# The index scores' eight weighted heads added by TensorE through diagonals instead of by VectorE

## The diff under test

ScalarE makes, beside each rectified head, a 128 x 128 diagonal of the queries' weights for that head (the identity scaled per partition by `IW`), in two buffers that lie in the not yet written `SCO` of the block. TensorE multiplies the diagonal by the rectified head and adds the eight products up in PSUM bank 4, one step behind the products of the heads. VectorE copies the sum to `SCO` once per block. The projections are left with banks 0 to 3. ScalarE starts the index work only when VectorE has scaled `IW` (`shares`). A search may start one x step later. In the diff, `pe_proj1` is cut: all its calls go from `0, 5` to `0, 4` in the same way; new names are also entered in a table of shared semaphores.

```diff
@@ -3274,7 +3274,7 @@
                 return
             if b == "c" and done["c"] >= 8 and done["p"] < 7:
                 return
-            if b == "y" and done["x"] < 4 * (done["y"] // 9 + 1):
+            if b == "y" and done["x"] < min(4 * (done["y"] // 9 + 1) + 1, 12):
                 return
             out.append(b)
             done[b] += 1
@@ -3303,40 +3303,40 @@
 
     def pe_proj1(self):
         k, l, XH, XL = self.k, self.l, self.XH, self.XL
-        pe_opening(k, ("cu", l, 0), self.norm, XH, XL, 0, 5)
-        yield
-        pe_proj(k, ("cu", l, 2), XH, XL, 0, 5)
+        pe_opening(k, ("cu", l, 0), self.norm, XH, XL, 0, 4)
+        yield
+        pe_proj(k, ("cu", l, 2), XH, XL, 0, 4)
...
@@ -3563,8 +3563,23 @@
 
 
 
+    def scale(self, i, h):
+        n = h % 2
+        return self.SCO[i][:, 128 * n:128 * n + 128]
+
     def pe_index(self):
         k, pe, at, l = self.k, self.k.pe, self.k.at, self.l
+        sums = {}
+
+        def weighed(i, u):
+            nk = 128 * (i + 1)
+            if u == 0:
+                sums[i] = k.open(4, 5, "weighed", l, i)
+            for h in (2 * u, 2 * u + 1):
+                pe.wait_ge(*at("scales", l, i, h))
+                pe.e.matmul(sums[i][:, 0:nk], self.scale(i, h), self.RL[h % 2][:, 0:nk], start=h == 0,
+                            stop=h == 7).then_inc(*pe.up("weighed", l, i, h))
+
         for i in range(1, 4):
             nk = 128 * (i + 1)
             for h in range(8):
@@ -3575,20 +3590,30 @@
                 pe.e.matmul(o[:, 0:nk], self.IQ[r:r + 32, h // 4, 128 * i:128 * i + 128], self.IK[r:r + 32, 0:nk],
                             start=True, stop=True).then_inc(*pe.up("ix", l, i, h))
                 if h % 2:
+                    if h > 1:
+                        weighed(i, h // 2 - 1)
+                    elif i > 1:
+                        weighed(i - 1, 3)
+                    if (i, h) == (3, 7):
+                        weighed(3, 3)
                     yield
 
     def ac_index(self):
         k, ac, at, l = self.k, self.k.ac, self.k.at, self.l
+        a = ac.e.activation
+        ac.wait_ge(*at("shares", l))
         for i in range(1, 4):
             nk = 128 * (i + 1)
             for h in range(8):
                 ac.wait_ge(*at("ix", l, i, h))
                 n = 8 * i + h - 8
                 if n >= 2:
-                    ac.wait_ge(*at("sc", l, 1 + (n - 2) // 8, (n - 2) % 8))
-                ac.e.activation(self.RL[h % 2][:, 0:nk], k.got("ix", l, i, h)[:, 0:nk], ACT.Relu,
-                                scale=32.0 ** -0.5).then_inc(*ac.free(("ix", l, i, h)))
+                    ac.wait_ge(*at("weighed", l, 1 + (n - 2) // 8, (n - 2) % 8))
+                a(self.RL[h % 2][:, 0:nk], k.got("ix", l, i, h)[:, 0:nk], ACT.Relu,
+                  scale=32.0 ** -0.5).then_inc(*ac.free(("ix", l, i, h)))
                 ac.note("rl", l, i, h)
+                a(self.scale(i, h), k.ident[:, :], ACT.Copy,
+                  scale=self.IW[:, i, h:h + 1]).then_inc(*ac.up("scales", l, i, h))
                 if h % 2:
                     yield
 
@@ -3604,22 +3629,21 @@
         k, ve, v, at, l = self.k, self.k.ve, self.k.ve.e, self.k.at, self.l
         MR = self.MR
         ve.wait_ge(*at("tkd", "iw", l))
-        v.tensor_scalar(self.IW, self.IW, 8.0 ** -0.5, None, ALU.mult).then_inc(*ve.up())
+        v.tensor_scalar(self.IW, self.IW, 8.0 ** -0.5, None, ALU.mult).then_inc(*ve.up("shares", l))
         v.tensor_copy(self.IDR[:, 0, :], k.ident[:, :])
         ve.after().tensor_copy(MR[0], k.CM[:, 384:512]).then_inc(*ve.up("m", l, 0))
+        def copy(i):
+            ve.wait_ge(*at("weighed", l, i, 7))
+            v.tensor_copy(self.SCO[i], k.got("weighed", l, i)[:, 0:128 * i + 128]).then_inc(*ve.free(("weighed", l, i)))
+            ve.note("sc", l, i, 7)
+
         for i in range(1, 4):
-            nk = 128 * (i + 1)
-            s = self.SCO[i]
-            for h in range(8):
-                wc = self.IW[:, i, h:h + 1]
-                x = self.RL[h % 2][:, 0:nk]
-                ve.wait_ge(*at("rl", l, i, h))
-                if h == 0:
-                    v.tensor_scalar(s, x, wc, None, ALU.mult).then_inc(*ve.up("sc", l, i, h))
-                else:
-                    ve.after().scalar_tensor_tensor(s, x, wc, s, ALU.mult, ALU.add).then_inc(*ve.up("sc", l, i, h))
-                if h % 2:
-                    yield
+            for u in range(4):
+                if u == 0 and i > 1:
+                    copy(i - 1)
+                if (i, u) == (3, 3):
+                    copy(3)
+                yield
 
     def ve_search(self):
         k, ve, v, at, l = self.k, self.k.ve, self.k.ve.e, self.k.at, self.l
```

More of the change, by code:

```diff
@@ L54 @@
                          "bsq", "bhv", "bhs"),
-          "quarters": ("m1", "n5", "n7", "m2", "n6", "m3", "n4", "sxh", "syh", "szh", "swh", "sxl", "syl", "szl", "swl", "s4", "t", "u2", "silu1", "silu2",
-                       "traw", "thi", "tlo"),
+          "quarters": ("shares", "m1", "n5", "n7", "m2", "n6", "m3", "n4", "sxh", "syh", "szh", "swh", "sxl", "syl", "szl", "swl", "s4", "t", "u2", "silu1", "silu2",
+                       "traw", "thi", "tlo", "weighed", "scales"),
           "operands": ("qn", "kn", "kT", "xM", "xTM", "xMT", "xHM", "xLM", "kv0", "SI", "dt", "mag", "gsub", "gexp", "gg",
@@ L3305, in pe_proj1 @@
         k, l, XH, XL = self.k, self.l, self.XH, self.XL
-        pe_opening(k, ("cu", l, 0), self.norm, XH, XL, 0, 5)
+        pe_opening(k, ("cu", l, 0), self.norm, XH, XL, 0, 4)
         yield
-        pe_proj(k, ("cu", l, 2), XH, XL, 0, 5)
+        pe_proj(k, ("cu", l, 2), XH, XL, 0, 4)
         yield
         for m in range(2):
-            pe_proj(k, ("iq", l, m), XH, XL, 0, 5)
+            pe_proj(k, ("iq", l, m), XH, XL, 0, 4)
             yield
-        pe_proj(k, ("ik", l), XH, XL, 0, 5)
+        pe_proj(k, ("ik", l), XH, XL, 0, 4)
         self.pe_tokens("iw", 64, 8)
@@ L3316, in pe_proj1 @@
         for m in (1, 3):
-            pe_proj(k, ("cu", l, m), XH, XL, 0, 5)
+            pe_proj(k, ("cu", l, m), XH, XL, 0, 4)
             yield
-        pe_tok(k, ("aqk", l), 512, XH, XL, AT4, 0, 5)
+        pe_tok(k, ("aqk", l), 512, XH, XL, AT4, 0, 4)
         yield
-        pe_tok(k, ("av", l), 256, XH, XL, AT4, 0, 5)
+        pe_tok(k, ("av", l), 256, XH, XL, AT4, 0, 4)
         yield
         for m in range(2):
-            pe_proj(k, ("cq", l, m), XH, XL, 0, 5)
+            pe_proj(k, ("cq", l, m), XH, XL, 0, 4)
             yield
-        pe_proj(k, ("ckv", l), XH, XL, 0, 5)
+        pe_proj(k, ("ckv", l), XH, XL, 0, 4)
         yield
-        pe_proj(k, ("kpe", l), XH, XL, 0, 5)
+        pe_proj(k, ("kpe", l), XH, XL, 0, 4)
         self.pe_latents()
@@ L3331, in pe_proj1 @@
         yield
-        pe_proj(k, ("bg", l), XH, XL, 0, 5)
+        pe_proj(k, ("bg", l), XH, XL, 0, 4)
         yield
         for key in ("bv", "br"):
-            pe_tok(k, (key, l), 256, XH, XL, AT4, 0, 5)
+            pe_tok(k, (key, l), 256, XH, XL, AT4, 0, 4)
             yield
-        pe_proj(k, ("bq", l), XH, XL, 0, 5)
+        pe_proj(k, ("bq", l), XH, XL, 0, 4)
         yield
-        pe_proj(k, ("bk", l), XH, XL, 0, 5)
+        pe_proj(k, ("bk", l), XH, XL, 0, 4)
     def pe_latents(self):
```

## The computation

```python
# L = 512, IDX_HEADS = 8, IDX_DIM = 32, Q_BLOCK = 128, topk = min(256, L // 4) = 128
z = rmsnorm(x, mix_norm) @ w_in          # aq ak av iq ik iw bq bk bv bg br cu dcq dckv dkpe
w = iw.astype(f32) * (IDX_HEADS ** -0.5)
s = relu(einsum('bthd,bsd->bths', iqb, ik) * IDX_DIM ** -0.5)
score = einsum('bths,bth->bts', s, wb)   # eight rectified heads, weighed per query and added up
score = where(causal, score, -inf)
_, sel = top_k(score, topk)              # attention of the block runs over these keys alone
```

## Where the time went without the edit

| what | value |
|---|---|
| time, median of 3 | 3802.94 us (3800.92 to 3808.05) |
| profiled execution, own time | 3804.55 us |
| its span | 3803.3 us |
| TensorE matmuls busy | 3610.9 us, 95% of the span |
| VectorE busy | 2725.6 us, 72% |
| ScalarE busy | 1543.3 us, 41% |
| the chain that ended last | TensorE 78%, VectorE 8% |
| granted TensorE clock, mean | 0.959 |

### Profiler output for the unedited kernel

One profiled execution on the slowest core, in us unless ns is written; L12 is line 12 of the kernel. 1 busy time (PEld: TensorE's weight loads), 2 busy tenths in 40 slices (PEclk: granted clock), 3 DMA queues, 4 the chain that ended last, 5 costly groups with the idle time before them and its releaser, 6 DMA issues.

```text
span 3803.3 us, 54158 instructions
## 1 busy us (share of the span) xinstructions
PE 3610.9 (95%) x21058; PEld 3173.5 (83%) x21058; DVE 2725.6 (72%) x4630; ACT 1543.3 (41%) x2744; POOL 982.3 (26%) x970
## 2 busy tenths in 40 slices
PE   9879999999999999999999689999999999689999
PEld 7767899988888888899877568998899877468997
DVE  5645899988788888688367935873687378746863
ACT  3254333444333333444333334443444343344442
POOL 8510012211445545045000100550154000101530
PEclk9679999999999999999999899999999998799999
DMA  3003288899999999456322103653365221013652
GB/s 131 12 1 94 89 257 269 268 320 331 365 379 382 396 393 388 152 162 172 120 62 72 36 1 94 177 162 120 91 187 163 89 73 55 20 39 109 188 153 72
DMA packets 296767, 631.83 MB, mean 166 GB/s; under 512 B 22256, under 2 KB 161680, under 8 KB 296384
## 3 DMA queue, kind: packets, MB, share of 16 engines
q1 hardware_dynamic: 249184, 456.30, 35.1%
q0 software_dynamic: 47232, 171.99, 15.5%
q10 hardware_dynamic: 96, 0.08, 0.0%
HBM read 574.54 MB, written 53.74 MB: 165 GB/s over the span
## 4 chain that ended last, share of the span: by engine, by line
PE 78%; DVE 8%; DMA 2%; ACT 2%; issue 1%; POOL 0%; DVEq 0%; SPq 0%; ACTq 0%; POOLq 0%
PE ps L374 24%; PE ps L375 23%; PE ps L376 23%; DVE arena L3537 1%; PE ps L2070 1%; PE ps L3075 1%; DVE arena L3636 1%; PE ps L607 1%; DVE st L3634 1%; PE ps L3103 1%; PE ps L3078 1%; DVE wlast L365 1%; DMA wraw<-in_ut 1%; PE ps L3085 0%; PE ps L3575 0%
## 5 line engine op out<-in xcount | busy, mean ns | idle before, releaser
L374 PE MATMUL ps<-XH,wlast 128*128 128x256 f32 (+3 forms) x2032 | 673.3, 331 | 17.7 <-DVE XL L654 12.6
L375 PE MATMUL ps<-XL,wlast 128*128 128x256 f32 (+3 forms) x2032 | 658.6, 324 | 0.0
L376 PE MATMUL ps<-XH,wlast 128*128 128x256 f32 (+3 forms) x2032 | 658.2, 324 | 0.0
L365 DVE TENSOR_TENSOR wlast<-wraw,wlast 128x1024 fp32r<-128x1024 f32 x310 | 378.9, 1228 | 228.1 <-ACT wlast L355 227.2
L355 ACT ACTIVATE wlast<-wraw 128x1024 fp32r<-128x1024 f32 x310 | 325.9, 1057 | 289.9 <-PE ps L376 223.6
L374 PEld LDWEIGHTS ps<-XH,wlast 128*128 128x128 f32 x2032 | 390.6, 192 | 41.3 <-issue 20.7
L376 PEld LDWEIGHTS ps<-XH,wlast 128*128 128x128 f32 x2032 | 390.0, 192 | 16.0
L375 PEld LDWEIGHTS ps<-XL,wlast 128*128 128x128 f32 x2032 | 390.8, 192 | 14.8
L365 DVE TENSOR_TENSOR wtwo<-wraw,wtwo 128x1024 fp32r<-128x1024 f32 x164 | 200.7, 1226 | 188.6 <-ACT wtwo L355 188.5
L2155 POOL DMA_INDIRECT arena<-in_u,arena x128 | 149.1, 1165 | 586.4 <-DVE arena L2256 431.8
L2155 POOL DMA_INDIRECT arena<-in_v,arena x128 | 226.3, 1768 | 205.2 <-DVE X L2279 101.4
(11 more groups left out here) (543 smaller groups left out, 9522.0 us busy)
## 6 DMA issues: line engine op xcount, KB each, us to landing
wraw<-in_ut SPq DMA_DIRECT2D x128, 512.0 KB, 5.1
wraw<-in_v SPq DMA_DIRECT2D x128, 512.0 KB, 7.0
wraw<-in_ffn_gu SPq DMA_DIRECT2D x104, 512.0 KB, 4.4
wraw<-in_ffn_down SPq DMA_DIRECT2D x88, 512.0 KB, 3.5
arena<-in_ffn_gu SPq DMA_DIRECT2D x72, 512.0 KB, 5.8
arena<-in_ffn_gu POOLq DMA_DIRECT2D x72, 512.0 KB, 5.6
wraw<-in_w_in SPq DMA_DIRECT2D x58, 512.0 KB, 3.8
acts<-arena SPq DMA_DIRECT2D x128, 192.0 KB, 5.5
```

The source lines that it names most:

```text
L365: ve.e.tensor_tensor(W.items[n][8], W.rawof(n), W.items[n][7], ALU.subtract).then_inc(*ve.up("wlo", n))
L374: mm(out, lh, rh, start=start, stop=False)
L375: mm(out, lh, rl, start=False, stop=False)
L376: return mm(out, ll, rh, start=False, stop=stop)
```

## Measured

The kernel now needs 1.1% more time.

The changed kernel takes 3840.6 us (median of four runs, 3836.41 to 3841.78); the kernel before, run beside it, 3801.93 us. The ratio is 1.0108, with a 95% interval from 1.0095 to 1.0121: slower, by 38.7 us or 1.0% between the medians.

What follows compares the result with a forecast made beforehand. TensorE was taken to set the pace in the index steps, with VectorE waiting for it. Added products 28, start wait 5, bank 2, less 8 given back, sum to +27 us: 3830 us, range 3813 to 3849.

Steps and rivals of the forecast that it cites:

- TensorE's added products: Index steps of each hybrid layer: 24 float32 matmuls per layer moved onto TensorE's path, about +14 us per layer, +28 in all.
- start wait: First layer's second index step: TensorE stands because ScalarE may not rectify before VectorE has scaled the weights, about +5 us.
- 128 rows cost what 32 do: Added matmuls priced like index products with the same moving columns: 6.0 + 4.4 + 3.5 = 13.9 us per layer.
- What is given back: Index products' waits for ScalarE partly vanish and VectorE's shorter queue gives time back: about -8 us in both layers.
- The lost bank: Token-wise projections on four banks instead of five wait for their predecessor's last eviction: +1 to +3 us in all.
- The rival: VectorE's queue sets the mixer's end, its 12 us per layer come off: about 3785 us; faster by over 0.2%, chance 0.09.

## Looking back

### Why the prediction was right in direction and range, and which of its terms were off

The forecast was 3830 us, in a range of 3813 to 3849, and slower with a chance of 0.84. The measured 3840.6 us lies 10.6 us above the forecast, and the change in time, +38.7, above the forecast +27. The step that gave the direction held; the closeness of the number is partly luck, as one large term was missing and others were off both ways.

**The main cause: TensorE's added products.** The forecast said that TensorE sets the pace of the mixer's first stage, so that work moved to it from VectorE moves onto the path. That held. The trace of the old kernel has TensorE busy 56.95 of 60 us in the stretch of the index products. The eight weighed products per block raise TensorE's work (its busy time times the granted clock, where 1.00 is 2.4 GHz) from 144.4 and 144.1 us to 163.0 in each layer's first stage, which ends where the attention stage begins, by 18.6 and 18.9 us, and the two first stages grew by 14.8 and 13.9 us. With products of the same columns added to the old kernel and nothing else, it took 3832.13 us instead of 3799.7, though these counted as 26 us of work per layer and so overstate the price. With the start wait and the bank loss both removed from the new one, it still took 3828.67 us against 3797.68. ScalarE's diagonals were still in that kernel; TensorE's matmuls stood only 0.2 us for one of them in the first layer of the changed kernel.

**Their size was too low.** The forecast took 13.9 us per layer, the price of the index products with the same columns. The added products were busy 19.6 us and raised the work by 18.6 and 18.9, about 5 us a layer more. The step that failed is "128 rows cost what 32 do". In the old kernel the four records of two index products with 512 columns took 1.13 us together where neither waited, and the four of two added products took 1.98. When another product was put ahead of each index product, one index product alone took 1.12 us: the old price was that of pairs that overlap.

**The start wait was seen in one layer and is in both.** In the changed kernel ScalarE may not rectify before VectorE has scaled the weights. The forecast priced that at 5 us in the first layer; TensorE stood 6.23 us there, and ScalarE waited 11.6 us for VectorE over both layers. With the weights' factor folded into the rectification, so that the wait is gone, the changed kernel took 3827.57 us, 13.0 less (10.8 less against the old kernel run beside it), and each first stage took 5 us less.

**What is given back.** The forecast had -8 us for shorter waits and VectorE's shorter queue. In the changed kernel idle time of TensorE in the first stages grew a little instead (24.5 to 26.0 us, 22.7 to 24.7), as the start wait ate the gain; without the start wait it is 19.0 and 19.3, which is 8.9 us less than in the old kernel and about what the forecast had. Something else gave time back: TensorE ran less at 1.2 GHz, and the time lost to the low clock fell from 10.2 and 13.5 us to 4.9 and 6.6. Behind the last index step TensorE, busy without a gap, took 25.55 us at a granted clock of 0.75 before and 21.65 at 0.92 after for the same projections. Why the clock was better isn't shown: it is not a matter of idle time alone, as the changed kernel with the fifth PSUM bank back stood less (21.3 and 21.1 us) and lost more to the clock (11.6 and 8.3). The two first stages together came to +28.7 us, near the forecast +27, but of other terms.

**The lost bank** was priced at 1 to 3 us for waits on evictions, from no row. With four banks alone the old kernel's first stages changed by -0.1 and +1.7 us, with idle time as before (24.4 and 22.7 us), so those waits are hardly there. It took 8.4 us more nonetheless; in its one trace, of the slowest of ten executions, the stages behind took 7.1 and 1.7 us more at a lower clock, which the forecast did not have. Giving the bank back in the changed kernel left it at 3837.0 us, which can't be told from 3840.6: TensorE's idle time in its first stages fell by 4.7 and 3.6 us, and the low clock took 6.7 and 1.7 more.

**The missing step: the clock in a stage that the change doesn't touch.** The attention stage behind it grew by 7.7 and 7.4 us with its 564 matmul records unchanged. The time that TensorE lost to the low clock there went from 11.6 to 22.3 us, and idle time fell by 2.6. A product of 64 rows and 384 columns takes 0.91 us before and 1.65 us at the matching place after. In these traces, one of each kernel, the two stages together make 15 of the 44 us by which the mixers grew, more than the 11 us that the forecast lacked. The Trainium skill, in "TensorE: Matmul & The Clock Gate", section "What's actually happening", says that the throttled clock is the default state and that activity releases it. The trace agrees on the fall: after about 13 us of standing still TensorE restarts at a granted clock of 0.50 in both kernels. But in the changed kernel it was busy 24.00 of 24 us at 0.50 to 0.53 in the attention stage, so the moment of release can't be read from its busy time.

What decides between the long form (141 to 142 us) and the short one (134 to 136) is open. It isn't the bank alone: with the fifth bank back the changed kernel still had the long form in both layers, and with four banks the old kernel had 141.5 us in one layer and 136.1 in the other. With the fifth bank back and the start wait gone as well, the changed kernel had 135.4 and 134.2 us. Nor is it the added work by itself, as the kernel with added products alone had the short form twice.

The forms already differ in the stage's first 6 us, when TensorE restarts at 1.2 GHz. Its microseconds 3 to 6 in the first layer, of before and then of after:

```profile
2147.20:2150.20 3.00, 3.00 (x6) 1.53 (x6) 2.92 (x8) 2.42 (x6) 2.81 (x11) 0.59 0.59 198
```

```profile
2156.60:2159.60 3.00, 3.00 (x8) 1.60 (x8) 2.92 (x8) 2.98 (x6) 2.81 (x10) 0.80 0.64 199
```

In these three microseconds the clock was 0.56 to 0.62 in the five stages that took 134.2 to 134.6 us, and 0.80 to 1.00 in the eleven that took 135.4 to 142.1. So the shortest stages go with a clock that rises later after the restart. No run sets that moment, so whether it decides, and what moves it, is not shown.

**The rival** was that VectorE's queue sets the end after all, at 3785 us, because its 12 us per layer come off. Half of it is so: the last 56.65 us of the first layer's first stage are VectorE's in both kernels (busy 53.75 and 53.74 us), and TensorE stands 12.9 and 13.9 us for it at the end. But the relief (152.98 to 140.84 us busy, 12.1 in all) lies ahead of that tail, mostly where TensorE was full or nearly so, and the tail only started later and the stage got longer.

### What to carry to other kernels

Before moving work between engines, look at the busy time of both in the very stretch: with TensorE at 95% and VectorE at 72% here, 18.6 us of work moved to the first made the stage 14.8 us longer, and 12.1 us taken off the second did not shorten it. VectorE did end the stage, but nothing was taken out of its last 56.65 us; ask not only which engine ends a stage, but whether the work that goes lies in its last stretch. Price a new product by one that is laid out alike: products of few rows that follow each other can overlap, so their busy time is no price for one of 128 rows. A wait that is put once at the head of a stream costs once per layer, so look for it in every layer; a constant factor can often be folded into an instruction that is there already. And run each arrangement whole, since taking work off TensorE can slow what follows it.

### What the runs showed of the hardware

Less work for TensorE made the kernel slower. With seven of eight added products cut to 32 columns, TensorE's work fell by 10 us per layer, but the first stages became 5 to 8 us longer than with the full products (201.6 and 199.2 us against 193.9 and 194.2), because the projections behind them ran at 1.2 GHz: 6.00 us busy of 6.00 at a granted clock of 0.51.

Two float32 products of 32 rows and 512 columns, read from different groups of 32 partitions, took 1.13 us together where neither waited; one between products of 128 rows took 1.12 us alone, and two of 128 rows took 1.98.

The same instruction stream of 564 records took from 134.2 to 142.1 us in eight kernels that leave it unchanged, and in one trace 141.5 and 136.1 us in two layers; the lost clock, 11.5 to 22.5 us, follows the length. Differences of some microseconds between variants of this kernel are therefore no evidence on the edit until the clock has been taken out.
